# Low parts of the split weight tiles: from a split between VectorE and GpSimd to VectorE alone

## The chip, the cores and the metric

The kernel runs on all 8 cores of one Trainium2 chip. Every core computes its own 64 of the 512 tokens of the output, with the context that those tokens need, and no core talks to another. The metric is the time of one execution in device microseconds (us), which is the time of the slowest core; lower is better.

## What is computed

The reference is a two-layer decoder trunk in fp32 with model width 1024, 16 heads of 64, and a hidden width of 4096:

```python
def reference(x, ...):
    h = x
    for layer in range(2):
        if layer == 0:                       # forgetting attention, causal, decay c from a gate
            h = h + fox_attention(rmsnorm(h) * g, w_in, b_f, g_q, g_k, w_out)
        else:                                # shared keys and values, window of 128, sinks, bias
            k, v = shared_kv(h, g_kv, w_kv, g_k)
            h = h + swa_sink_attention(rmsnorm(h) * g, w_q, g_q, k, v, sinks, rel_bias, w_out)
        u = (rmsnorm(h) * g) @ w_up
        h = h + (square(relu(u))) @ w_down
    return h
```

## The kernel before

**Split products.** Everything up to the end of the first layer is multiplied as a sum of products of high and low parts. A weight tile `raw` is 128 x 2048 fp32 (1 MB). ScalarE copies it into `w_hi`, a tile of type fp32r (function `high`, L568), and then `w_lo = raw - w_hi` is made, also as fp32r (function `low`). TensorE multiplies activations with `w_hi` and with `w_lo` (L1243 to L1245, L1259 to L1261, L1279 and L1280, L1367 and L1368). The activations are split likewise (`xn_hl`, `k_hl`, `q_hl`, `o_hl`, `xg_hl`, `r_hl`). The second layer multiplies `raw` tiles in one pass (L1548) and needs no `low`.

**Who makes the low parts.** There are 48 split tiles. Tiles 0 and 1 come with the input in 8 chunks; the other 46 each have one `low` on VectorE (L831) and one on GpSimd (L489). `lo_columns(t)` cuts the 2048 columns: VectorE has the first 1408 in the 14 tiles of the first attention, 1920 in tiles `UA0` and `UA0 + 1`, and 1280 in the other 30; GpSimd has the rest (640, 128, 768). In the 8 input chunks VectorE makes columns 0 to 175 of the 272 of `first_lo` (L876), and GpSimd the other 96 (L495) and the 256 columns of the second tile (L497). VectorE counts on the semaphore `lo_dve` and GpSimd on `lo_pool`. TensorE waits for both ahead of a tile (`split_ready`), and so does SP ahead of the load that overwrites a `raw` slot (L428).

GpSimd also makes the low part of the keys of each pair of heads (`k_hl`, L511), the low part of the middle values of the first network (`r_hl`, L542), and a running sum of squares at the end of layer 1 (`w_sum`, L532).

**Order of the work.** Every engine has one hand-written queue, taken in order. The stages, with the times of the profiled execution:

- The start, to about 33 us: 8 input chunks. ScalarE makes the high parts, VectorE the low part of the activations (L862) and its share of the weights.
- The first attention, 73 to 190 us: 8 pairs of heads. In iteration `i` VectorE goes through `outs(i - 1)` (L969, L973), `qk_refine(i + 1)` (L836, L839), `maxima(i)` (L951), `qk_raw(i + 2)`, `qk_norm(i + 1)`, `sq_low(i + 2)` (L922), `low(i + 7)`, `probs_sum(i)` (L960, L962, L964), `o_low(i - 1)` and `q_low(i + 1)`. TensorE's order in iterations 0 to 4 is:

```python
                max_scores(i)
                queries(i + 2)
                scores(i)
                keys(i + 3, 0, 4)
                head_sums(i + 2)
                outputs(i)
                dens(i)
                keys(i + 3, 4, KC)
```

  `dens(i)` (L1362) multiplies `p_sum`, which VectorE's `probs_sum(i)` makes, and `outs(i)` on VectorE waits for it.
- The change to the first network, 185 to 207 us: the output projection, the residual sums, the split of the input, the tiles `UA0`, `UA0 + 1`, `UA0 + 2`.
- The first network, to 347 us: 16 up tiles and 16 down tiles, each 16 pairs of matmuls (L1367, L1368). Per up tile VectorE does L1084, L1086 and one `low`, GpSimd one `low` and L542.
- The second layer, to the end: 32 tiles of the second network are streamed (L1548).

Of the kernel before, what the change touches and what calls it, by code (L numbers as in the profile page):

```python
# [34 lines left out]
HEADS = 16  # L35
# [131 lines left out]
def build(nc, x, first, tiles, b_f, sinks_in, rel_bias, consts, pad, pad_window, out):  # L167
    with ExitStack() as ctx:
# [162 lines left out]
        def bank(b, c=0, n=512):  # L331
            return ps[:, 512 * b + c:512 * b + c + n]


        FIRST_LO = 176
        LAST = KC - 1
# [17 lines left out]
                             "negc_turned", "negc_t_ready"))  # L354
        first_hi_ready, first_lo_dve, first_lo_pool = (sem(n) for n in ("first_hi_ready", "first_lo_dve", "first_lo_pool"))
        w_hi_ready, lo_dve, lo_pool, tile_used = (sem(n) for n in ("w_hi_ready", "lo_dve", "lo_pool", "tile_used"))
        v_stored = sem("v_stored")
# [30 lines left out]

        def lo_columns(t):

            if t in (UA0, UA0 + 1):

                return 1920
            return 1408 if t < OA0 + 4 else 1280


        STARTS = 16 * 6
# [7 lines left out]
        def _(sp):  # L405
# [4 lines left out]
            def load(t):  # L410
# [5 lines left out]
                elif before is None and s == INPUT_SLOT:  # L416

                    sp.wait_ge(tile_used, KV0 + 1)
                elif before is None and BASE_SLOTS + LATE_SLOTS <= s < INPUT_SLOT:

                    sp.wait_ge(tile_used, SPLIT_TILES[RING_ORDER[(s - BASE_SLOTS - LATE_SLOTS) // 2]][-1] + 1)
                elif before is None and BASE_SLOTS <= s < INPUT_SLOT:

                    sp.wait_ge(o_lo_ready, PAIRS)
                elif before is not None and before < N_SPLIT:

                    sp.wait_ge(lo_dve, before + 1)
                    sp.wait_ge(lo_pool, before + 1)  # L428
                elif before is not None:

                    sp.wait_ge(tile_used, before + 1)
# [52 lines left out]
        def _(pool):  # L484
            G = nc.gpsimd
            def low(t):
                pool.wait_ge(w_hi_ready, t - 1)
                c = slice(lo_columns(t), TILE)
                G.tensor_tensor(w_lo[split_slot(t)][:, c], raw[raw_slot(t)][:, c], w_hi[split_slot(t)][:, c].bitcast(F32),  # L489
                                ALU.subtract).then_inc(lo_pool, 1)  # L490

            for k in range(KC):
                pool.wait_ge(first_hi_ready, k + 1)
                c = slice(FIRST_LO, NV + HEADS)
                G.tensor_tensor(first_lo[:, k, c], w_first[:, k, c], first_hi[:, k, c].bitcast(F32), ALU.subtract)  # L495
                c = slice(NV * k, NV * k + NV)
                ins = G.tensor_tensor(w_lo[split_slot(1)][:, c], w_second[:, k, :], w_hi[split_slot(1)][:, c].bitcast(F32), ALU.subtract)  # L497
                if k < LAST:
                    ins.then_inc(first_lo_pool, 1)
                else:  # L500
                    ins.then_inc(lo_pool, 2)
            pool.wait_ge(lo_pool, 2)
            pool.wait_ge(x_added, KC // 2)
            G.memset(g_ones[:], 1.0).then_inc(ones_ready, 1)
            for t in range(2, AHEAD):
                low(t)

            def k_low(i):
# [6 lines left out]
            pool.wait_ge(k_lo_ready, 1)  # L515
            for i in range(PAIRS):
                low(i + AHEAD)
                if i + 1 < PAIRS:

                    pool.wait_ge(den_done, i + 1)  # L520
                    k_low(i + 1)
            low(OA0 + 3)
            low(UA0)

# [8 lines left out]

            for t in range(UA0 + 1, N_SPLIT):
                low(t)
                if t >= DA0 + 6 and t % 2 == DA0 % 2:
                    window_add((t - DA0 - 6) // 2)
                j = t - UA0 - RING
                if 0 <= j < FC // 2:

                    pool.wait_ge(r_hi_ready, j + 1)
                    G.tensor_tensor(r_hl[:, 2 * j:2 * j + 2, W:2 * W], up_sq[:, j % 2],  # L542
                                    r_hl[:, 2 * j:2 * j + 2, 0:W].bitcast(F32), ALU.subtract).then_inc(r_lo_ready, 1)

            for c in range(KC - 3, KC):
                window_add(c)
# [278 lines left out]
        def _(dve):  # L825
            V = nc.vector

            def low(t):
                dve.wait_ge(w_hi_ready, t - 1)
                c = slice(0, lo_columns(t))  # L830
                V.tensor_tensor(w_lo[split_slot(t)][:, c], raw[raw_slot(t)][:, c], w_hi[split_slot(t)][:, c].bitcast(F32),  # L831
                                ALU.subtract).then_inc(lo_dve, 1)
# [39 lines left out]
            for k in range(KC):  # L872
                x_low(k)
                dve.wait_ge(first_hi_ready, k + 1)
                c = slice(0, FIRST_LO)
                ins = V.tensor_tensor(first_lo[:, k, c], w_first[:, k, c], first_hi[:, k, c].bitcast(F32), ALU.subtract)  # L876
                if k < LAST:
# [354 lines left out]
        def _(pe):  # L1232
# [5 lines left out]
            def split_ready(t):  # L1238
                pe.wait_ge(lo_dve, t + 1)
                pe.wait_ge(lo_pool, t + 1)  # L1240

# [139 lines left out]
            for k in range(KC):  # L1381
# [8 lines left out]
                if k < LAST:  # L1390
                    pe.wait_ge(first_lo_dve, k + 1)
                    pe.wait_ge(first_lo_pool, k + 1)
                else:
# [379 lines left out]
```

## Time and profile before

| what | us |
|---|---|
| three executions, median (lowest to highest) | 447.32 (446.04 to 447.57) |
| the profiled execution | 448.32 |
| its span on core 5, the slowest | 446.5 |
| the spans of the other cores | 440.5 to 445.9 |
| TensorE busy, core 5 | 433.4 |
| VectorE, ScalarE, GpSimd busy, core 5 | 284.1, 223.1, 173.7 |

A span runs from a core's first to its last instruction. The profile page and all rows are of core 5, with times in us from the start of the span. A row of a timeline has the start, the length, the engine (PE is TensorE, PEld its weight load, DVE VectorE, ACT ScalarE, POOL GpSimd), the line of the code, and the operation with what it writes and reads. What stands in brackets is the idle time of the engine just before, and what ended it.

### The profile page before, as it was taken

How to read it: one execution, taken by the hardware profiler on the slowest of the kernel's cores; microseconds unless marked ns; L12 is line 12 of the kernel's file. 1: busy time of each engine (PE TensorE's matmuls, PEld its weight loads, DVE VectorE, ACT ScalarE, POOL GpSimd, SP SyncE). 2: the span in 40 equal slices, each digit the busy share in tenths (PEclk: the TensorE clock that was granted, in tenths of full speed). 3: DMA queues.
4: the chain of work that ended last, by engine and by line, in shares of the span. 5: the costliest groups of instructions: out<-in, count | busy, mean ns of one | idle time of the engine just before them, and what ended most of it. 6: DMA issues, size and time to landing. Idle time of an engine off the chain costs nothing.

```text
span 446.5 us, 7287 instructions; the slowest of 8 cores (440.5 to 446.5 us)
## 1 busy us (share of the span) xinstructions
PE 433.4 (97%) x2930; PEld 357.2 (80%) x2930; DVE 284.1 (64%) x438; ACT 223.1 (50%) x384; POOL 173.7 (39%) x100
## 2 busy tenths in 40 slices
PE   5999999999999999998999999999999999999997
PEld 4988998788877998988999999999999675433332
DVE  2789656898898876698999977545662354211100
ACT  4945534886678725675877767345350134110000
POOL 2741521212332022304899999776774300000000
PEclk9999999999999999999999999999999999999999
DMA  7946773316333122299976676668967999999994
GB/s 199 318 144 170 283 221 158 141 54 161 142 142 143 54 89 96 94 286 322 353 266 227 244 250 222 219 243 251 359 249 241 307 342 343 338 342 346 343 346 183
DMA packets 17857, 103.04 MB, mean 231 GB/s; under 512 B 2032, under 2 KB 4224, under 8 KB 6688
## 3 DMA queue, kind: packets, MB, share of 16 engines
q1 hardware_dynamic: 17792, 102.57, 67.9%
q8 instruction: 23, 0.38, 0.3%
q14 instruction: 10, 0.08, 0.0%
q10 hardware_dynamic: 32, 0.02, 0.0%
HBM read 102.26 MB, written 0.31 MB: 230 GB/s over the span
## 4 chain that ended last, share of the span: by engine, by line
PE 89%; DVE 6%; ACT 2%; DMA 1%; issue 1%; POOL 0%; DVEq 0%; ACTq 0%
PE ps L1367 23%; PE ps L1548 14%; PE ps L1368 10%; PE ps L1243 4%; PE ps L1244 3%; PE ps L1245 3%; PE ps L1279 3%; PE ps L1259 3%; PE ps L1331 3%; PE ps L1260 3%; PE ps L1261 3%; PE ps L1354 2%; DVE w_lo L831 2%; PE ps L1620 2%; PE ps L1344 1%; DMA first_in<-first 1%
## 5 line engine op out<-in xcount | busy, mean ns | idle before, releaser
L489 POOL TENSOR_TENSOR w_lo<-raw,w_hi 128x768 fp32r<-128x768 f32 (+2 forms) x46 | 120.8, 2628 | 77.9 <-ACT w_hi L568 77.9
L568 ACT ACTIVATE w_hi<-raw 128x2048 fp32r<-128x2048 f32 x46 | 87.8, 1913 | 38.4 <-PE ps L1368 32.0
L831 DVE TENSOR_TENSOR w_lo<-raw,w_hi 128x1280 fp32r<-128x1280 f32 (+2 forms) x46 | 83.0, 1806 | 29.2 <-ACT w_hi L568 29.1
L1367 PE MATMUL ps<-xg_hl,w_hi 128*128 128x384 f32 x256 | 74.8, 365 | 2.5 <-DVE w_lo L831 1.8
L1367 PE MATMUL ps<-r_hl,w_hi 128*128 128x384 f32 x256 | 74.3, 364 | 0.0
L1368 PE MATMUL ps<-r_hl,w_lo 128*128 128x192 f32 x256 | 64.4, 252 | 0.0
L1368 PE MATMUL ps<-xg_hl,w_lo 128*128 128x192 f32 x256 | 64.3, 251 | 0.0
L1367 PEld LDWEIGHTS ps<-xg_hl,w_hi 128*128 128x128 f32 x256 | 48.0, 188 | 3.5 <-DVE w_lo L831 2.3
L1368 PEld LDWEIGHTS ps<-r_hl,w_lo 128*128 128x128 f32 x256 | 48.9, 191 | 0.0
L1368 PEld LDWEIGHTS ps<-xg_hl,w_lo 128*128 128x128 f32 x256 | 48.9, 191 | 0.0
L1367 PEld LDWEIGHTS ps<-r_hl,w_hi 128*128 128x128 f32 x256 | 48.1, 188 | 0.0
L511 POOL TENSOR_TENSOR k_hl<-c_n,k_hl 128x512 fp32r<-128x512 f32 x8 | 10.5, 1315 | 73.1 <-PE ps L1362 73.1
L1548 PE MATMUL ps<-raw,xg_b 128*64 128x512 f32 x128 | 28.5, 595 | 0.0
L1548 PE MATMUL ps<-raw,r_b 128*64 128x512 f32 x128 | 28.0, 594 | 0.0
L1259 PE MATMUL ps<-w_hi,xn_hl 128*128 128x256 f32 x96 | 27.7, 288 | 0.0
L1260 PE MATMUL ps<-w_hi,xn_hl 128*128 128x256 f32 x96 | 27.1, 283 | 0.0
L1261 PE MATMUL ps<-w_lo,xn_hl 128*128 128x256 f32 x96 | 27.1, 283 | 0.0
L1243 PE MATMUL ps<-xn_hl,w_hi 128*128 128x512 f32 x64 | 25.9, 405 | 0.0
L1244 PE MATMUL ps<-xn_hl,w_hi 128*128 128x512 f32 x64 | 25.3, 395 | 0.0
L1245 PE MATMUL ps<-xn_hl,w_lo 128*128 128x512 f32 x64 | 25.2, 393 | 0.0
L542 POOL TENSOR_TENSOR r_hl<-up_sq,r_hl 128x384 fp32r<-128x384 f32 x16 | 21.1, 1316 | 5.8 <-ACT r_hl L729 5.8
L1548 PEld LDWEIGHTS ps<-raw,r_b 128*64 128x64 f32 x128 | 8.9, 137 | 17.6 <-issue 16.6
(259 smaller groups left out, 863.3 us busy)
## 6 DMA issues: line engine op xcount, KB each, us to landing
raw<-tiles SPq DMA_DIRECT2D x87, 1024.0 KB, 10.3
bias<-c_rows SPq DMA_DIRECT2D x8, 512.0 KB, 5.7
first_in<-first SPq DMA_DIRECT2D x7, 520.0 KB, 12.1
h<-x SPq DMA_DIRECT2D x1, 768.0 KB, 11.4
hk<-ext SPq DMA_DIRECT2D x2, 384.0 KB, 10.2
first_in<-first SPq DMA_DIRECT2D x1, 542.0 KB, 6.2
ctemp<-consts SPq DMA_DIRECT2D x1, 512.0 KB, 16.0
kept<-consts SPq DMA_DIRECT2D x1, 320.0 KB, 14.6
```

Source lines behind the costliest of these rows:

```text
L489: G.tensor_tensor(w_lo[split_slot(t)][:, c], raw[raw_slot(t)][:, c], w_hi[split_slot(t)][:, c].bitcast(F32), ALU.subtract).then_inc(lo_poo ...
L568: A(w_hi[split_slot(t)][:], raw[raw_slot(t)][:], ACT.Copy).then_inc(w_hi_ready, 1)
L831: V.tensor_tensor(w_lo[split_slot(t)][:, c], raw[raw_slot(t)][:, c], w_hi[split_slot(t)][:, c].bitcast(F32), ALU.subtract).then_inc(lo_dve, 1)
L1243: mm(dst, st_hi, mv_hi, start=start, stop=False)
L1244: mm(dst, st_hi, mv_lo, start=False, stop=False)
L1245: return mm(dst, st_lo, mv_hi, start=False, stop=stop)
L1259: mm(dst, xn_hi[:, k, tok], wh[:, k, :], start=k == 0, stop=False)
L1260: mm(dst, xn_lo[:, k, tok], wh[:, k, :], start=False, stop=False)
L1261: ins = mm(dst, xn_hi[:, k, tok], wl[:, k, :], start=False, stop=k == KC - 1)
L1367: mm(dst, st_hi, mv, start=start, stop=False)
L1368: return mm(dst[:, 0:W], st_lo, mv[:, 0:W], start=False, stop=stop)
L1548: ins = mm(ps[OWN * half:OWN * half + OWN, 512 * dst_bank:512 * dst_bank + 512], st, w[:, 512 * half:512 * half + 512], start=start, stop= ...
```

## The change

VectorE's `low` takes all 2048 columns, and it takes over GpSimd's two subtractions of every input chunk. GpSimd has no `low` any more, and the semaphores `lo_pool` and `first_lo_pool` go, with the waits on them. GpSimd's queue then holds the keys' low parts, the middle values' low parts, and the window's sums, in this order, with the same waits of their own.

```diff
                     sp.wait_ge(lo_dve, before + 1)
-                    sp.wait_ge(lo_pool, before + 1)
...
         @block.gpsimd
...
-            def low(t):
-                pool.wait_ge(w_hi_ready, t - 1)
-                c = slice(lo_columns(t), TILE)
-                G.tensor_tensor(w_lo[split_slot(t)][:, c], raw[raw_slot(t)][:, c], w_hi[split_slot(t)][:, c].bitcast(F32),
-                                ALU.subtract).then_inc(lo_pool, 1)
...
             k_low(0)
             pool.wait_ge(k_lo_ready, 1)
-            for i in range(PAIRS):
-                low(i + AHEAD)
-                if i + 1 < PAIRS:
-
-                    pool.wait_ge(den_done, i + 1)
-                    k_low(i + 1)
-            low(OA0 + 3)
-            low(UA0)
+            for i in range(PAIRS - 1):
+                pool.wait_ge(den_done, i + 1)
+                k_low(i + 1)
...
-            for t in range(UA0 + 1, N_SPLIT):
-                low(t)
-                if t >= DA0 + 6 and t % 2 == DA0 % 2:
-                    window_add((t - DA0 - 6) // 2)
-                j = t - UA0 - RING
-                if 0 <= j < FC // 2:
-
-                    pool.wait_ge(r_hi_ready, j + 1)
-                    G.tensor_tensor(r_hl[:, 2 * j:2 * j + 2, W:2 * W], up_sq[:, j % 2],
-                                    r_hl[:, 2 * j:2 * j + 2, 0:W].bitcast(F32), ALU.subtract).then_inc(r_lo_ready, 1)
-
-            for c in range(KC - 3, KC):
+            for j in range(FC // 2):
+                pool.wait_ge(r_hi_ready, j + 1)
+                G.tensor_tensor(r_hl[:, 2 * j:2 * j + 2, W:2 * W], up_sq[:, j % 2],
+                                r_hl[:, 2 * j:2 * j + 2, 0:W].bitcast(F32), ALU.subtract).then_inc(r_lo_ready, 1)
+            for c in range(KC):
                 window_add(c)
...
             def low(t):
                 dve.wait_ge(w_hi_ready, t - 1)
-                c = slice(0, lo_columns(t))
-                V.tensor_tensor(w_lo[split_slot(t)][:, c], raw[raw_slot(t)][:, c], w_hi[split_slot(t)][:, c].bitcast(F32),
+                V.tensor_tensor(w_lo[split_slot(t)][:], raw[raw_slot(t)][:], w_hi[split_slot(t)][:].bitcast(F32),
                                 ALU.subtract).then_inc(lo_dve, 1)
...
                 dve.wait_ge(first_hi_ready, k + 1)
-                c = slice(0, FIRST_LO)
-                ins = V.tensor_tensor(first_lo[:, k, c], w_first[:, k, c], first_hi[:, k, c].bitcast(F32), ALU.subtract)
+                V.tensor_tensor(first_lo[:, k, :], w_first[:, k, :], first_hi[:, k, :].bitcast(F32), ALU.subtract)
+                c = slice(NV * k, NV * k + NV)
+                ins = V.tensor_tensor(w_lo[split_slot(1)][:, c], w_second[:, k, :], w_hi[split_slot(1)][:, c].bitcast(F32), ALU.subtract)
...
             def split_ready(t):
                 pe.wait_ge(lo_dve, t + 1)
-                pe.wait_ge(lo_pool, t + 1)
```

VectorE's queue at the first input chunk, before and with the change (L862 and L819 are the same operation, the low part of the activations; L876 and L832 write `first_lo`):

```order
L862 SCALAR_TENSOR_TENSOR xn_hl<-first_in,xn_hl 128x512
L876 TENSOR_TENSOR first_lo<-first_in,first_hi 128x176
L862 SCALAR_TENSOR_TENSOR xn_hl<-first_in,xn_hl 128x512
L876 TENSOR_TENSOR first_lo<-first_in,first_hi 128x176
...
L819 SCALAR_TENSOR_TENSOR xn_hl<-first_in,xn_hl 128x512
L832 TENSOR_TENSOR first_lo<-first_in,first_hi 128x272
L834 TENSOR_TENSOR w_lo_102<-first_in,w_hi_97 128x256
L819 SCALAR_TENSOR_TENSOR xn_hl<-first_in,xn_hl 128x512
L832 TENSOR_TENSOR first_lo<-first_in,first_hi 128x272
L834 TENSOR_TENSOR w_lo_102<-first_in,w_hi_97 128x256
```

Each chunk gets a third VectorE instruction, and the second is 96 columns longer.

VectorE's queue in iteration 2 of the attention, from `sq_low(4)` to `outs(2)`, before and with the change:

```order
L922 TENSOR_TENSOR c_lo<-c_sq,c_hi_room 128x704
L831 TENSOR_TENSOR w_lo_101<-raw_79,w_hi_96 128x1408
L960 TENSOR_TENSOR p_sum<-p_t 128x384
L962 TENSOR_TENSOR p_sum<-p_sum,p_t 128x384
L964 TENSOR_TENSOR p_sum<-p_sum,p_t 128x2x128
...
L880 TENSOR_TENSOR c_lo<-c_sq,c_hi_room 128x704
L788 TENSOR_TENSOR w_lo_101<-raw_79,w_hi_96 128x2048
L918 TENSOR_TENSOR p_sum<-p_t 128x384
L920 TENSOR_TENSOR p_sum<-p_sum,p_t 128x384
L922 TENSOR_TENSOR p_sum<-p_sum,p_t 128x2x128
```

The order is the same; the `low` in it, which stands ahead of the three sums of `p_sum`, is 640 columns longer.

VectorE's queue from tile `UA0 + 1` to `UA0 + 3`, before and with the change (`n_sq` is the fold of the squares for the norm):

```order
L831 TENSOR_TENSOR w_lo_101<-raw_79,w_hi_96 128x1920
L848 TENSOR_TENSOR n_sq<-n_sq 128x768
L848 TENSOR_TENSOR n_sq<-n_sq 128x384
L848 TENSOR_TENSOR n_sq<-n_sq 128x192
L831 TENSOR_TENSOR w_lo_102<-raw_80,w_hi_97 128x1280
...
L788 TENSOR_TENSOR w_lo_101<-raw_79,w_hi_96 128x2048
L805 TENSOR_TENSOR n_sq<-n_sq 128x768
L805 TENSOR_TENSOR n_sq<-n_sq 128x384
L805 TENSOR_TENSOR n_sq<-n_sq 128x192
L788 TENSOR_TENSOR w_lo_102<-raw_80,w_hi_97 128x2048
```

Here too the order stays, and the two `low` are longer by 128 and by 768 columns.

## Rows read from the trace of the kernel before

**Rows 1.** The page: busy time by engine; the chain that ended last, by engine.

```profile
PE 433.4 (97%) x2930; PEld 357.2 (80%) x2930; DVE 284.1 (64%) x438; ACT 223.1 (50%) x384; POOL 173.7 (39%) x100
PE 89%; DVE 6%; ACT 2%; DMA 1%; issue 1%; POOL 0%; DVEq 0%; ACTq 0%
```

**Rows 2.** Waits of TensorE: who for whom, us in total, times, longest.

```profile
PE ps L1367 <- DVE w_lo L831: 1.8, 2, 1.3
PEld ps L1362 <- DVE p_sum L964: 1.1, 5, 0.2
PEld ps L1548 <- DMA raw<-tiles: 1.0, 2, 0.7
```

**Rows 3.** Timeline of the first input chunk: start, length, instruction.

```profile
8.43 0.33 DVE L876 TENSOR_TENSOR first_lo<-first_in,first_hi 128x176 fp32r<-128x176 f32 x1
8.97 0.73 POOL L497 TENSOR_TENSOR w_lo<-first_in,w_hi 128x256 fp32r<-128x256 f32 x1
9.84 0.56 PE L1398 MATMUL ps<-first_hi,xn_hl 128*128 128x272 f32 x1 [3.61 <-POOL w_lo L497]
```

**Rows 4.** Timeline of VectorE and GpSimd in the first network.

```profile
209.66 0.56 DVE L1086 SCALAR_TENSOR_TENSOR up_sum<-up_sum,n_y 128x384 f32<-128x384 f32 x1
...
239.77 3.10 POOL L489 TENSOR_TENSOR w_lo<-raw,w_hi 128x768 fp32r<-128x768 f32 x1
241.66 1.63 DVE L1086 SCALAR_TENSOR_TENSOR up_sum<-up_sum,n_y 128x384 f32<-128x384 f32 x1
242.84 1.33 POOL L542 TENSOR_TENSOR r_hl<-up_sq,r_hl 128x384 fp32r<-128x384 f32 x1
243.21 2.30 DVE L831 TENSOR_TENSOR w_lo<-raw,w_hi 128x1280 fp32r<-128x1280 f32 x1
```

**Rows 5.** Busy time in a stretch of the first network: PE, PEld, DVE, ACT, POOL, clock, DMA.

```profile
222.00:280.00 58.00, 58.00 (x401) 58.00 (x401) 51.71 (x39) 42.11 (x51) 56.52 (x28) 1.00 0.69 238
```

**Rows 6.** Timeline of attention, from the end of iteration 1 to that of 2.

```profile
98.16 0.20 PEld L1362 LDWEIGHTS ps<-p_sum,kept 128*64 128x64 f32 x4 [0.23 <-DVE p_sum L964]
...
101.41 2.24 POOL L489 TENSOR_TENSOR w_lo<-raw,w_hi 128x640 fp32r<-128x640 f32 x1 [1.30 <-ACT w_hi L568]
...
109.04 1.62 DVE L831 TENSOR_TENSOR w_lo<-raw,w_hi 128x1408 fp32r<-128x1408 f32 x1
110.61 0.56 DVE L960 TENSOR_TENSOR p_sum<-p_t 128x384 f32<-128x384 f32 x1
...
112.28 0.20 PEld L1362 LDWEIGHTS ps<-p_sum,kept 128*64 128x64 f32 x4 [0.22 <-DVE p_sum L964]
```

**Rows 7.** Timeline of VectorE in attention, iteration 6, and after iteration 7.

```profile
170.10 0.56 DVE L960 TENSOR_TENSOR p_sum<-p_t 128x384 f32<-128x384 f32 x1 [0.59 <-ACT p_t L660]
...
185.16 1.62 DVE L831 TENSOR_TENSOR w_lo<-raw,w_hi 128x1408 fp32r<-128x1408 f32 x1 [0.19 <-ACT w_hi L568]
...
188.87 0.36 DVE L978 TENSOR_TENSOR o_hl<-o_f,o_hl 128x192 fp32r<-128x192 f32 x1 [0.43 <-ACT o_hl L666]
189.15 2.15 DVE L831 TENSOR_TENSOR w_lo<-raw,w_hi 128x1920 fp32r<-128x1920 f32 x1
```

**Rows 8.** Timeline of TensorE and GpSimd, 200 to 207 us.

```profile
200.60 0.44 PE L1367 MATMUL ps<-xg_hl,w_hi 128*128 128x384 f32 x1 [0.49 <-DVE w_lo L831]
205.24 0.51 PE L1511 MATMUL ps<-n_sq,kept 128*128 128x192 f32 x2
207.03 0.45 PE L1367 MATMUL ps<-xg_hl,w_hi 128*128 128x384 f32 x1 [1.28 <-DVE w_lo L831]
...
201.66 3.96 POOL L489 TENSOR_TENSOR w_lo<-raw,w_hi 128x768 fp32r<-128x768 f32 x2 [4.88 <-ACT w_hi L568]
```

**Rows 9.** The chain that ended last, 200 to 207 us: start, us, what.

```profile
200.55 0.88 DVE n_sq L848
...
202.04 1.89 DVE n_sq L848
203.94 3.05 DVE w_lo L831
```

More of the change, by code:

```diff
@@ L332, in bank @@
             return ps[:, 512 * b + c:512 * b + c + n]
-        FIRST_LO = 176
         LAST = KC - 1
@@ L354, in build @@
                              "negc_turned", "negc_t_ready"))
-        first_hi_ready, first_lo_dve, first_lo_pool = (sem(n) for n in ("first_hi_ready", "first_lo_dve", "first_lo_pool"))
-        w_hi_ready, lo_dve, lo_pool, tile_used = (sem(n) for n in ("w_hi_ready", "lo_dve", "lo_pool", "tile_used"))
+        first_hi_ready, first_lo_dve = sem("first_hi_ready"), sem("first_lo_dve")
+        w_hi_ready, lo_dve, tile_used = (sem(n) for n in ("w_hi_ready", "lo_dve", "tile_used"))
         v_stored = sem("v_stored")
@@ L387, in build @@
             sem(n) for n in ("ub_scaled", "r_nat_ready", "r_turned", "r_b_ready", "out_ready", "out_stored"))
[L389 to L394, printed above, removed]
         STARTS = 16 * 6
@@ L485, in _ @@
             G = nc.gpsimd
-            def low(t):
-                pool.wait_ge(w_hi_ready, t - 1)
-                c = slice(lo_columns(t), TILE)
-                G.tensor_tensor(w_lo[split_slot(t)][:, c], raw[raw_slot(t)][:, c], w_hi[split_slot(t)][:, c].bitcast(F32),
-                                ALU.subtract).then_inc(lo_pool, 1)
[L492 to L502, printed above, removed]
             pool.wait_ge(x_added, KC // 2)
             G.memset(g_ones[:], 1.0).then_inc(ones_ready, 1)
-            for t in range(2, AHEAD):
-                low(t)
             def k_low(i):
@@ L532, in window_add @@
                     G.tensor_tensor(w_sum[:], before, w_sq[:, c % 2, :], ALU.add).then_inc(w_added, 1)
-            for t in range(UA0 + 1, N_SPLIT):
-                low(t)
-                if t >= DA0 + 6 and t % 2 == DA0 % 2:
-                    window_add((t - DA0 - 6) // 2)
-                j = t - UA0 - RING
-                if 0 <= j < FC // 2:
-                    pool.wait_ge(r_hi_ready, j + 1)
-                    G.tensor_tensor(r_hl[:, 2 * j:2 * j + 2, W:2 * W], up_sq[:, j % 2],
-                                    r_hl[:, 2 * j:2 * j + 2, 0:W].bitcast(F32), ALU.subtract).then_inc(r_lo_ready, 1)
-            for c in range(KC - 3, KC):
+            for j in range(FC // 2):
[3 more added lines that the diff above has]
+            for c in range(KC):
                 window_add(c)
@@ L1391, in _ @@
                     pe.wait_ge(first_lo_dve, k + 1)
-                    pe.wait_ge(first_lo_pool, k + 1)
                 else:
```

## The prediction

> **What bounds the kernel now.** I read the page first. TensorE is busy for 433.4 of 446.5 us and holds 89% of the chain that ended last, VectorE 6% [rows 1]. So the change can only matter where TensorE waits, or comes to wait, for a low part. The waits of TensorE name the places: two of 1.8 us in total for a `low` of VectorE, five of 0.2 us each (on the weight load) for `p_sum`, which follows a `low` on VectorE [rows 2], and one of 3.6 us at the first input chunk, which ends with GpSimd's share of it [rows 3]. The timelines then tell how much room there is around each.
>
> VectorE and GpSimd hold each other up. The same VectorE instruction L1086 takes 0.56 us when GpSimd is idle, and 1.63 us when it begins at 241.66 under a GpSimd subtraction that ends at 242.87; its own 0.4 to 0.5 us comes after that [rows 4]. The next `low` of 1280 columns begins at 243.21 under GpSimd's L542 and takes 2.30 us [rows 4]. In the first network GpSimd is busy 56.52 of 58 us, and TensorE still 58 of 58 at a granted clock of 1.00 [rows 5], so there the mutual waits are hidden.
>
> **What VectorE's longer instructions cost.** Alone, 1408 columns take 1.62 us [rows 6] and 1920 take 2.15 [rows 7], which is 1.035 ns a column. 2048 columns are then 2.15 + 128 x 1.035 ns = 2.28 us: 0.66 more than 1408 and 0.13 more than 1920. In proportion to 1408 columns it would be 2.36 (0.74 more), my upper end.
>
> **The start: -0.5 us.** TensorE begins the first chunk at 9.84, 0.14 after GpSimd's L497 ends at 9.70 [rows 3]. With the change VectorE begins `first_lo` at 8.43 as before. Its 272 columns take 0.33 + 96 x 1.035 ns = 0.43, and the 256 columns after it 0.41, with the 0.08 by which neighbours overlap taken off once: the end is at 9.19, 0.5 before 9.70. Later chunks put 0.5 us more on VectorE each. TensorE, with 17 matmuls a chunk, is behind VectorE from the second one on, which covers that; were it not behind, each chunk would cost the 0.5. All that follows on TensorE's queue moves up by 0.5, as nothing else waits there until the attention. The bounds are -0.5 and 0 (another wait takes over).
>
> **Attention, iterations 0 to 4: +3.3 us.** Here I expect the loss. In iteration 2 the `low` runs from 109.04, the sums of `p_sum` begin at 110.61 right behind it, and the weight load of `dens` at 112.28 has waited 0.22 us for them [rows 6]. TensorE has nothing else ahead of `dens`. The five waits [rows 2] are iterations 0 to 4, 14.1 us apart (98.16 to 112.28 [rows 6]), so there is no cover for a longer `low`: each costs TensorE the full 0.66. The delay isn't made good in the next iteration, because `outs(i)` and all of VectorE's queue behind it wait for `dens(i)`: 5 x 0.66 = 3.3 us. GpSimd's share is no help to remove: it runs at 101.41 to 103.65 [rows 6], over 5 us ahead of VectorE's part of the same tile, in time that TensorE doesn't wait for. In iteration 6 the sums waited 0.59 us for ScalarE [rows 7], which covers all but 0.07 of the 0.66, and TensorE comes to `dens` later still; in iterations 5 and 7 the room is larger. These three add nothing; were that cover gone, each would add 0.66. The bounds are 0 (a cover that I don't see) and 5 x 0.74 = 3.7.
>
> **The change to the first network: -0.4 us.** From 185.16 on VectorE is the chain. The tile at 185.16 is 0.66 longer and `UA0` at 189.15 is 0.13 longer [rows 7], so the `low` of `UA0 + 1` begins 0.79 later, and with its own 0.13 TensorE begins this tile 0.92 later than 200.60 [rows 8], at 201.52. It takes until 205.24 for it and about 0.5 for L1511 [rows 8], so it could begin `UA0 + 2` 5.15 us on, at 206.67. VectorE meanwhile folds `n_sq`, from 200.55 + 0.92 = 201.47. The last step of the fold took 1.89 us for 192 columns [rows 9] under GpSimd's subtraction of 201.66 [rows 8], where an equal one takes 0.36 [rows 7]. It begins 1.49 after the first [rows 9], at 202.96, and ends at 203.32. The `low` of `UA0 + 2`, 3.05 us for 1280 columns under GpSimd [rows 9], takes 2.28 for 2048 without it and ends at 205.60, before TensorE needs it. So TensorE begins at 206.67 and not at 207.03 [rows 8], 0.4 earlier. The upper bound is +0.9, if the 3.05 and the 1.89 stay.
>
> The Trainium skill (SBUF — State Buffer, section "Who interferes with whom") says that a VectorE instruction with two SBUF inputs and a GpSimd instruction that reads SBUF exclude each other for a whole instruction. By that rule the trace agrees: 1.63 us against 0.56.
>
> **The first network: 0.** Per up tile VectorE will have 0.56 for L1086 [rows 4], as much for L1084, whose tile has the same size, and 2.28: 3.4 us, and at most one wait behind GpSimd's L542, whose 1.33 us [rows 4] already hold a wait; that is 4.7 at the very most, against TensorE's 4.64 for a tile (200.60 to 205.24 [rows 8]). A `low` there is made two tiles ahead of its use. What hides it is TensorE's own 100% [rows 5]; should it be uncovered, it costs the excess over 4.64 in each of 14 tiles. Down tiles have less on VectorE. GpSimd's remaining work loses only its queue ahead of it, and the window's sums stay behind values that come late.
>
> **SP's queue: 0.** In attention `raw` slots come free 0.66 later, four tiles ahead of use. In the network they come free when VectorE ends instead of GpSimd, which is earlier. TensorE waited 1.0 us in two places for loads at the end [rows 2]; I count none of it as gained.
>
> **The sum.** -0.5 + 3.3 - 0.4 = +2.4 us. The profiled execution would go from 448.32 to 450.7. It lies 1.0 above the median of the runs, 447.32, so for the median I say 449.7. A measurement of this kernel can tell 0.3% (1.3 us) from no change, so "slower" begins at 448.7 and "faster" ends at 446.0.
>
> **Rivals.**
> - *VectorE's longer `low` is hidden in attention.* Then only -0.5 and -0.4 are left: 446.4, no change that can be told. For it: the two engines stand in line for one another [rows 4], so a split of a tile may save little to begin with. Against it: in attention GpSimd's share is made at another time, and `dens` already waits [rows 6]. Chance 0.12.
>
>   The rule of the Trainium skill above, taken for every tile, speaks for this rival: halves that exclude each other cost as much as the whole, and the sum would be -0.9 instead of +2.4.
> - *Faster, by earlier loads.* If attention costs nothing and the `raw` slots that come free earlier in the first network also fill the second network's stream sooner, TensorE's 1.0 us of waits for loads [rows 2] goes too: 445.4. The point from which it decides is the end of the `low` in the down tiles: VectorE alone has to end before GpSimd's share did. Against it: TensorE is late, not the loads, over nearly all of the stream. Chance 0.08.
> - *VectorE becomes the bound of the up tiles.* If it stands behind GpSimd twice in a tile, 3.4 + 2 x 1.33 = 6.1 us against 4.64, for 14 tiles: +20 us, 467. Against it: GpSimd has only one instruction a tile left. Chance 0.04.
> - *The change doesn't do what it says*: the queues show that it does; no chance given.
>
> **How the numbers follow.** My forecast has 0.76; its own range is 448.3 (one term of the attention covered) to 451.4 (+3.7, with nothing gained at the start or in the transition), both with the runs' spread. The range of 447.2 to 451.4 reaches toward the first rival and leaves out the others. Slower is nine tenths of the forecast and the last rival, 0.72; the same is the first rival and the forecast's low end, 0.20; faster is 0.08.
>
> **What would show it.** TensorE's first matmul of the input at about 9.3. `low` of 128x2048 at 2.28 us in attention. The wait of `dens` for `p_sum` up from 0.2 to about 0.9 us, five times, and iterations 14.8 us apart where they were 14.1. The third step of the fold at 0.36 us, and no wait of TensorE ahead of `UA0 + 2`. L1086 mostly at 0.56. The attention step is wrong if the iterations stay 14.1 us apart; the whole is wrong if TensorE waits in the first network.

## The result

| kernel | median us (lowest to highest, runs) |
|---|---|
| before | 447.59 (446.04 to 448.69, 8) |
| changed | 449.90 (448.78 to 450.67, 8) |

The ratio is 1.005, with a 95% interval of 1.0037 to 1.0063: 2.3 us slower, where 449.7 had been forecast. The time came out as the sum had it. Its terms did not all do so: the attention's loss is there, the gain at the start is there in part, the gain in the transition is larger than forecast, and a slower pace of TensorE in the first network, on four cores instead of two, takes some of it back.

In the changed kernel's trace core 6 is the slowest, with a span of 447.1 us. Lines have moved: L788 is `low` (L831 before), L1319 `dens` (L1362), L918, L920 and L922 the sums of `p_sum`, L1044 the old L1086, L501 the old L542, L1324 and L1325 the network's matmuls (L1367, L1368), L1354 the first matmul of the input (L1398). The page gives busy time by engine, its chain that ended last, and the group of `low`:

```profile
PE 432.1 (97%) x2930; PEld 356.8 (80%) x2930; DVE 283.3 (63%) x446; ACT 222.2 (50%) x384; POOL 61.0 (14%) x38
...
PE 79%; DVE 10%; DMA 4%; ACT 2%; SPq 2%; issue 1%; DVEq 0%; ACTq 0%
...
L788 DVE TENSOR_TENSOR w_lo<-raw,w_hi 128x2048 fp32r<-128x2048 f32 x46 | 105.2, 2289 | 30.9 <-ACT w_hi L526 30.9
```

VectorE makes all the low parts and is busy no longer than before, 283.3 us against 284.1 [rows 1]. What it took over is paid for by what it no longer waits on GpSimd: L1044 takes 618 ns in the mean where it took 1283. VectorE's busy time says nothing of the loss; the waits of TensorE do (core 6; the first two rows are the matmuls', the last the weight loads'):

```profile
PE ps L1319 <- DVE p_sum L922: 3.0, 5, 0.6
...
PE ps L1369 <- DVE ext_sb L947: 1.4, 1, 1.4
...
PEld ps L1319 <- DVE p_sum L922: 4.2, 5, 0.8
```

The five waits of `dens` rose from 1.1 to 4.2 us [rows 2]: 0.62 each, where 0.66 had been forecast. The same place of iteration 2 as in [rows 6], VectorE alone:

```profile
108.03 0.89 DVE L880 TENSOR_TENSOR c_lo<-c_sq,c_hi_room 128x704 fp32r<-128x704 f32 x1 [0.69 <-ACT c_hi_room L582]
108.84 2.28 DVE L788 TENSOR_TENSOR w_lo<-raw,w_hi 128x2048 fp32r<-128x2048 f32 x1
```

The `low` takes the 2.28 us of the forecast, and the sums stand behind it. Iterations 0 to 4 are 14.74 us apart (14.12 before).

In the transition, VectorE on the same core:

```profile
200.80 2.29 DVE L788 TENSOR_TENSOR w_lo<-raw,w_hi 128x2048 fp32r<-128x2048 f32 x1
203.00 1.94 DVE L805 TENSOR_TENSOR n_sq<-n_sq 128x768 f32<-128x768 f32 x3
204.86 4.49 DVE L788 TENSOR_TENSOR w_lo<-raw,w_hi 128x2048 fp32r<-128x2048 f32 x2
```

The three steps of the fold take 1.94 us together, and two whole `low` 4.49; in [rows 9] one step alone had 1.89 and one `low` of 1280 columns 3.05. No wait is left ahead of `UA0 + 2`. The stretch of the first network that [rows 5] show, with the same columns:

```profile
222.00:280.00 58.00, 58.00 (x402) 58.00 (x401) 44.12 (x39) 41.63 (x51) 27.52 (x13) 1.00 0.75 242
```

VectorE has room, 44.12 of 58 us, and TensorE still fills the stretch. Now GpSimd is the one that is held up:

```profile
212.62 1.02 POOL L501 TENSOR_TENSOR r_hl<-up_sq,r_hl 128x384 fp32r<-128x384 f32 x1 [35.67 <-ACT r_hl L687]
215.76 2.16 POOL L501 TENSOR_TENSOR r_hl<-up_sq,r_hl 128x384 fp32r<-128x384 f32 x1 [2.13 <-ACT r_hl L687]
```

The first L501 has no `low` beside it and takes 1.02 us; the second begins inside VectorE's `low` of 214.75 to 217.04 and takes 2.16. The rule that VectorE with two SBUF inputs and a GpSimd instruction that reads SBUF exclude each other (the Trainium skill, SBUF — State Buffer, "Who interferes with whom") agrees with this row too.

**Where the time went, by stage.** A core's start depends on when its first input chunk lands (4.4 to 7.5 us in these traces), so the stages are counted from VectorE's first instruction on that chunk. Each number is the mean of the 8 cores of one profiled execution; "network" runs from the matmul of the norm's sum (L1511 before) to the first matmul of the second layer's keys (L1557), and "rest" from there to the end of TensorE's last matmul.

| kernel | landing to first `dens` | first to last `dens` | to the norm's sum | network | rest |
|---|---|---|---|---|---|
| before | 76.45 | 101.78 | 19.45 | 139.72 | 96.89 |
| changed | 77.21 | 104.25 | 20.36 | 138.19 | 96.53 |
| attention alone | 77.67 | 104.25 | 20.07 | 139.09 | 97.60 |
| start and network | 76.66 | 101.76 | 19.69 | 138.86 | 97.92 |
| start alone | 76.61 | 101.79 | 19.49 | 139.69 | 97.45 |
| network alone | 77.00 | 101.79 | 19.66 | 138.86 | 97.12 |

The changed row minus the first is +0.8 +2.5 +0.9 -1.5 -0.4 = +2.3 us. Iteration 0 lies in the first column, so its share of the attention's loss does too. That column scatters most: the cores of one kernel lie 1.3 to 3.4 us apart in it. The network column hides two levels: before, six cores have 139.1 and two have 141.6; changed, four have 136.8 or 136.9 and four have 139.5 or 139.6. The last two comparisons below were made where the granted clock of several cores was 0.95 to 0.98, also for the kernel before (457.9 to 462.7 us); of them I use mostly lengths of single stages.

### The profile page after: what moved, and what is told of

Same layout as the page of the kernel before. It is cut to its first block, busy times and chain, and to the rows that moved or that the text cites. A ratio compares the mean times of both kernels' runs of the same rounds, so it can differ in the third digit from the quotient of the medians.

```text
span 447.1 us, 7168 instructions; the slowest of 8 cores (442.2 to 447.1 us)
## 1 busy us (share of the span) xinstructions
PE 432.1 (97%) x2930; PEld 356.8 (80%) x2930; DVE 283.3 (63%) x446; ACT 222.2 (50%) x384; POOL 61.0 (14%) x38
## 4 chain that ended last, share of the span: by engine, by line
PE 79%; DVE 10%; DMA 4%; ACT 2%; SPq 2%; issue 1%; DVEq 0%; ACTq 0%
PE ps L1324 25%; PE ps L1504 14%; PE ps L1325 11%; DMA padw<-pad_window 4%; DVE w_lo L788 4%; PE ps L1216 3%; PE ps L1236 3%; PE ps L1217 3%; PE ps L1218 3%; PE ps L1200 2%; PE ps L1201 2%; PE ps L1202 2%; PE ps L1576 2%; PE ps L1269 1%; PE ps L1237 1%
## 5 line engine op out<-in xcount | busy, mean ns | idle before, releaser
L788 DVE TENSOR_TENSOR w_lo<-raw,w_hi 128x2048 fp32r<-128x2048 f32 x46 | 105.2, 2289 | 30.9 <-ACT w_hi L526 30.9
L1324 PE MATMUL ps<-xg_hl,w_hi 128*128 128x384 f32 x256 | 74.7, 365 | 1.9 <-DVE xg_hl L1017 1.3
L1324 PE MATMUL ps<-r_hl,w_hi 128*128 128x384 f32 x256 | 74.3, 364 | 0.0
L1325 PE MATMUL ps<-r_hl,w_lo 128*128 128x192 f32 x256 | 64.4, 252 | 0.0
L1325 PE MATMUL ps<-xg_hl,w_lo 128*128 128x192 f32 x256 | 64.3, 251 | 0.0
L1324 PEld LDWEIGHTS ps<-xg_hl,w_hi 128*128 128x128 f32 x256 | 48.1, 188 | 2.6 <-DVE xg_hl L1017 1.2
L1325 PEld LDWEIGHTS ps<-r_hl,w_lo 128*128 128x128 f32 x256 | 48.9, 191 | 0.0
L1325 PEld LDWEIGHTS ps<-xg_hl,w_lo 128*128 128x128 f32 x256 | 48.9, 191 | 0.0
L1324 PEld LDWEIGHTS ps<-r_hl,w_hi 128*128 128x128 f32 x256 | 48.1, 188 | 0.0
L501 POOL TENSOR_TENSOR r_hl<-up_sq,r_hl 128x384 fp32r<-128x384 f32 x16 | 32.6, 2037 | 69.2 <-ACT r_hl L687 69.2
L1216 PE MATMUL ps<-w_hi,xn_hl 128*128 128x256 f32 x96 | 28.4, 295 | 0.0
L1217 PE MATMUL ps<-w_hi,xn_hl 128*128 128x256 f32 x96 | 27.9, 290 | 0.0
L600 ACT ACTIVATE diag<-kept,neg_max 128x128 fp32r<-128x128 f32 (+1 forms) x32 | 10.3, 369 | 25.5 <-DVE neg_max L909 25.5
```

Of the source, the lines that this page charges most:

```text
L788: V.tensor_tensor(w_lo[split_slot(t)][:], raw[raw_slot(t)][:], w_hi[split_slot(t)][:].bitcast(F32), ALU.subtract).then_inc(lo_dve, 1)
L1216: mm(dst, xn_hi[:, k, tok], wh[:, k, :], start=k == 0, stop=False)
L1217: mm(dst, xn_lo[:, k, tok], wh[:, k, :], start=False, stop=False)
L1324: mm(dst, st_hi, mv, start=start, stop=False)
L1325: return mm(dst[:, 0:W], st_lo, mv[:, 0:W], start=False, stop=stop)
```

## The experiments

A measured ratio is the time over that of the kernel before, taken in the same session.

**One part of the change at a time.** In the kernel before, `lo_columns` gives VectorE the whole tile in one stage only, and GpSimd and the waits for it skip those tiles:

```diff
         def lo_columns(t):
-            if t in (UA0, UA0 + 1):
-                return 1920
-            return 1408 if t < OA0 + 4 else 1280
+            if t < OA0 + 4:
+                return TILE
+            return 1920 if t in (UA0, UA0 + 1) else 1280
```

> The kernel before, in which only the 14 tiles of the first attention (2 to OA0 + 3) get their whole low part from VectorE; the start and the network tiles stay split as before. My theory (the longer low of VectorE stands ahead of the sums of p_sum, and TensorE has no cover for it in iterations 0 to 4) expects +3.3 us: ratio 1.007, iterations 14.75 us apart where they were 14.1, and a wait of the weight load of dens near 0.85 us each, five times. Rival A (the loss of the whole change comes from the start and from the change to the network, and attention hides the longer low) expects 1.000 and iterations 14.1 us apart. GpSimd's part still present elsewhere should change nothing of it.

Measured: 1.0079 (1.006 to 1.0098), +3.5 us. Intervals of iterations 0 to 4: 14.74 us. TensorE's weight load on core 0:

```profile
PEld ps L1367 <- DVE p_sum L968: 4.2, 5, 0.8
```

Here L1367 is `dens`. The attention alone costs more than the whole change does, so the other parts give something back. Rival A is out.

The complement (whole tiles from `UA0` on and in the input chunks, 1408 columns in attention):

> The complement: the input chunks and all network tiles from VectorE alone as in the change, the attention's 14 tiles split at 1408 columns as before. My theory expects the two other terms of the sum alone, -0.9 us (ratio 0.998), iterations 14.1 us apart, and no wait of TensorE ahead of UA0 + 2. Rival A expects the whole +2.4 us here (1.005). Should the start be worth nothing, -0.4 us (0.999).

Measured: 0.9965 (0.9945 to 0.9984), -1.6 us; intervals 14.12 us. The sign is right, and the size nearly twice the forecast. The parts add up to what the whole does: 3.5 - 1.6 = +1.9 us, within the intervals of 2.3.

The input chunks alone (GpSimd's two subtractions of each chunk moved to VectorE):

> The kernel before, in which only the 8 input chunks get their low parts from VectorE alone. My theory expects -0.5 us (0.999), which by the time alone can't be told from nothing; in the trace the first matmul of the input comes 0.5 us sooner after the landing of the first chunk. Rival B (VectorE's 0.5 us more for each chunk makes the work behind the chunks on its queue late, since the changed kernel's profile has TensorE waiting 1.4 us for ext_sb where it waited 0.5, and new 0.7 us for v_r) expects 0 to +1 us: the time from the first matmul of the input to the first dens grows by 0.5 to 1 us.

Measured: 0.9994 (0.9981 to 1.0007), -0.3 us, whose interval holds both 0 and the forecast. TensorE's first matmuls of chunks 0 and 1 in the kernel before on core 3, where the first chunk landed at 7.0 us:

```profile
9.80 0.56 PE L1398 MATMUL ps<-first_hi,xn_hl 128*128 128x272 f32 x1 [3.57 <-POOL w_lo L497]
10.62 0.43 PE L1398 MATMUL ps<-first_hi,xn_hl 128*128 128x272 f32 x1
...
14.31 0.31 PE L1398 MATMUL ps<-first_hi,xn_hl 128*128 128x272 f32 x1
14.71 0.29 PE L1398 MATMUL ps<-first_hi,xn_hl 128*128 128x272 f32 x1
```

and with the chunks on VectorE, same core, landing at 7.1 us:

```profile
9.39 0.57 PE L1391 MATMUL ps<-first_hi,xn_hl 128*128 128x272 f32 x1 [3.16 <-DVE w_lo L869]
10.21 0.43 PE L1391 MATMUL ps<-first_hi,xn_hl 128*128 128x272 f32 x1
...
14.00 0.31 PE L1391 MATMUL ps<-first_hi,xn_hl 128*128 128x272 f32 x1
14.40 0.29 PE L1391 MATMUL ps<-first_hi,xn_hl 128*128 128x272 f32 x1
```

From the landing, the first matmul comes 0.5 us sooner, as forecast (2.3 against 2.8 us). After its idle time TensorE goes through the first chunk slowly, and the earlier begin is in part spent there: blocks of three matmuls are 0.68 us apart there (9.76 to 10.44 in this run) and 0.38 in the second chunk, though the granted clock of both stretches is 1.00 in the kernel before. How long that lasts differs from core to core: over the ten profiles taken at the full clock, the second chunk begins 5.4 to 7.5 us after the landing where the chunks are split, and 4.9 to 7.0 where VectorE makes them alone. Both ends are 0.5 sooner, but one core compared with one says little.

So do two profiles. To the first `dens` this pair shows no gain: 76.61 against 76.45 us in the mean, with cores up to 1.5 us apart. All ten profiles together show one. Up to the first matmul of the scores (L1312 before), some 10 us ahead of the first `dens`, it is 66.13 us from the landing in the mean of the 40 cores with the split start and 65.78 in the 40 with the chunks on VectorE: 0.35 sooner, give or take 0.3. On cores whose input landed after 5.5 us it is 0.6 (66.35 and 65.76, give or take 0.3), on the others 0.1 (65.90 and 65.80, give or take 0.5). The `low` of tile 2, ahead of the scores too, is whole in one of the five split kernels and in three of the others; among kernels that have it short, the cores that landed late are 0.5 apart (66.39 and 65.89). So a gain is there, about 0.35 in the mean; of the growth by 0.5 to 1 us from the first matmul to the first `dens` that Rival B expects, these profiles show 0.15 in the mean up to the scores, and 0.4 on the cores that landed early.

The network's tiles alone (`return 1408 if t < OA0 + 4 else TILE`, start split):

> The kernel before, in which only the tiles of the first network (UA0 on) get their whole low part from VectorE; start and attention stay split. My theory expects -0.3 to -0.9 us (0.998 to 0.9993; the low of OA0 + 3 is short here, so UA0 + 1 is only 0.26 us later than before): no wait of TensorE ahead of UA0 + 2, L1086 mostly at 0.56 us, and TensorE busy throughout the network as before. Rival C (VectorE's busier queue makes the network's tiles late) expects +1 us or more, with waits of TensorE for w_lo in the up tiles.

Measured: 0.9969 (0.9955 to 0.9983), -1.4 us, beyond the forecast. The 0.2 us more ahead of the norm's sum are as worked out (19.66 against 19.45). The network itself is shorter by 2.2 us on the cores at its faster level (136.86 against 139.10). By the starts of the matmuls, all of it lies at two tiles. `UA0 + 2` begins 0.21 us after the matmul of the norm's sum where it began 1.79 after it, so 1.6 sooner; the idle row that I had counted said 1.28. The other is a second wait, ahead of `UA0 + 4`, which I had not counted. In the trace of before on core 4 (0.31 on core 5):

```profile
213.44 0.41 PE L1367 MATMUL ps<-xg_hl,w_hi 128*128 128x384 f32 x1 [0.47 <-issue]
```

and GpSimd on the same core:

```profile
210.19 3.15 POOL L489 TENSOR_TENSOR w_lo<-raw,w_hi 128x768 fp32r<-128x768 f32 x1 [1.15 <-ACT w_hi L568]
```

GpSimd's part of this tile ends at 213.34, 0.10 ahead of TensorE; VectorE's part was done at 211.64. With whole tiles on VectorE the wait is gone, and `UA0 + 4` begins 4.55 us after `UA0 + 3` where it was 5.18: 0.6 sooner. Rival C is out: TensorE has no wait in the up tiles.

**Where on VectorE's queue the work stands.** The theory says that the loss is what stands ahead of the sums, not how much VectorE has to do. In the changed kernel:

```diff
-                low(i + AHEAD)
+                low_first(i + AHEAD)     # columns 0 to 1407
                 probs_sum(i)
                 if 0 < i < PAIRS - 2:
                     o_low(i - 1)
                 if i + 1 < PAIRS:
                     q_low(i + 1)
+                low_second(i + AHEAD)    # columns 1408 to 2047
```

> The changed kernel, in which VectorE makes the low part of an attention tile in two pieces: columns 0 to 1407 where the whole stood, ahead of the sums of p_sum, and columns 1408 to 2047 behind q_low. VectorE's work stays the same (and one fixed cost more); only 0.66 us of it is moved to behind the sums. My theory (the length of what stands ahead of the sums is the loss) expects iterations 14.1 to 14.3 us apart, and about -3 us against the changed kernel: ratio to the kernel before 0.998 (between 0.9965 and 1.000). A rival (VectorE has too much to do in an iteration, wherever it stands: its busy time plus its waits fill the 14.1 us) expects iterations 14.7 us apart and 1.005.

Measured: 1.0097 (1.0078 to 1.0115), the opposite of the forecast, with intervals of 14.12 to 14.20 us in iterations 0 to 4, which were exactly the forecast. The loss begins with one new wait, in the last iteration (core 3; the interval between the last two `dens` is 18.51 us where it was 12.23):

```profile
PE ps L1336 <- DVE w_lo L799: 3.5, 1, 3.5
```

```profile
178.55 1.62 DVE L794 TENSOR_TENSOR w_lo<-raw,w_hi 128x1408 fp32r<-128x1408 f32 x1
...
182.79 0.56 DVE L929 TENSOR_TENSOR p_sum<-p_t 128x384 f32<-128x384 f32 x1 [2.62 <-ACT p_t L618]
...
184.32 0.82 DVE L799 TENSOR_TENSOR w_lo<-raw,w_hi 128x640 fp32r<-128x640 f32 x1
```

The second piece (L799) of tile `OA0 + 2` stands behind sums that wait 2.62 us for ScalarE, and TensorE needs this tile before it gets to `outputs(7)`. The wait is 3.48 or 3.49 us on all eight cores, but only core 6 lost no more than about that (15.89 us). On the seven others the granted clock fell to 0.50 (1.2 GHz) behind it, and the last interval is 17.4 to 18.7. Core 3 (the stretch, its length, busy time and instructions of PE, PEld, DVE, ACT and POOL, the granted clock, DMA):

```profile
184.00:186.00 2.00, 0.81 (x3) 0.81 (x4) 2.00 (x3) 2.00 (x2) 0.00 (x0) 0.56 0.00 0
186.00:188.00 2.00, 2.00 (x10) 2.00 (x9) 1.34 (x1) 0.36 (x1) 0.00 (x0) 0.50 0.24 49
188.00:190.00 2.00, 2.00 (x12) 1.56 (x12) 0.00 (x0) 0.00 (x0) 0.00 (x0) 0.50 0.98 365
190.00:192.00 2.00, 2.00 (x19) 1.42 (x16) 0.12 (x1) 0.00 (x0) 0.00 (x0) 0.73 1.00 414
```

So of the 6.3 us that this core lost there, 3.5 is the wait, and most of the rest is the clock that fell after it. The mistake was to move the piece in iterations whose `low` is not in the way. The other edit puts the whole `low` behind `q_low` in iterations 0 to 4:

> The changed kernel, in which the whole low of iterations 0 to 4 stands behind q_low, and so behind the sums of p_sum. The sums can then begin only when ScalarE has made p_t (110.38 us in iteration 2, where the low begins at 108.84 now), so VectorE idles 1.5 us ahead of them and the whole low of 2.28 us falls between them and outs. By my theory the wait of dens goes (0.85 to about 0.1 us), but outs comes some 1.5 us late behind it, which the idle time ahead of the maxima (0.8 us in that iteration) covers only in part: iterations 14.3 to 15 us apart, ratio 0.999 to 1.006. A rival (only the wait of dens counts) expects what the two pieces give, 0.998.

Measured: 1.0123 (1.0104 to 1.0143); intervals of 15.41 and then 15.68 us, worse than the forecast. Iteration 2 on VectorE, core 2:

```profile
109.24 0.89 DVE L880 TENSOR_TENSOR c_lo<-c_sq,c_hi_room 128x704 fp32r<-128x704 f32 x1 [0.70 <-ACT c_hi_room L582]
111.63 0.56 DVE L918 TENSOR_TENSOR p_sum<-p_t 128x384 f32<-128x384 f32 x1 [1.49 <-ACT p_t L618]
...
113.70 2.29 DVE L788 TENSOR_TENSOR w_lo<-raw,w_hi 128x2048 fp32r<-128x2048 f32 x1
115.90 1.35 DVE L927 RECIPROCAL den<-ps 128x192 f32<-128x192 f32 x1
```

The idle 1.49 us is what was foreseen; that `outs` then comes at 115.90, with no idle time of VectorE ahead of it, is the price. The rival that only the wait of `dens` counts is out.

**How much room the attention has.** The network on VectorE, and in attention VectorE's share cut to 1152 columns:

> Start split as before, network tiles from VectorE alone, and in the attention VectorE's share cut from 1408 to 1152 columns (GpSimd has 896). My theory expects the wait of dens to fall with it, 0.2 us five times to near 0, so up to -1.1 us beyond the run with only the network changed (0.9969): 0.9945, iterations 13.9 us apart. If p_t sets the begin of the sums (it is ready 0.2 us ahead of them before the change) the gain ends at 0.2 us an iteration. A rival (GpSimd's longer share meets VectorE's instructions and holds them up) expects 0.997 to 1.002 and longer VectorE instructions between 101 and 105 us.

Measured: 0.9975 (0.9962 to 0.9988), no better than with 1408 columns; intervals still 14.12 us. Iteration 2 on core 3:

```profile
109.03 1.35 DVE L833 TENSOR_TENSOR w_lo<-raw,w_hi 128x1152 fp32r<-128x1152 f32 x1
...
110.60 0.56 DVE L962 TENSOR_TENSOR p_sum<-p_t 128x384 f32<-128x384 f32 x1 [0.22 <-ACT p_t L662]
...
112.27 0.20 PEld L1365 LDWEIGHTS ps<-p_sum,kept 128*64 128x64 f32 x4 [0.22 <-DVE p_sum L966]
```

The sums begin where they began with 1408 columns, now because `p_t` is late, and `dens` waits the same 0.22 us. At 1408 columns the `low` and ScalarE's `p_t` end together: below, nothing is won, and above, the longer `low` costs nearly its full length (0.62 us an interval for 0.66).

**The two paces of the network.** This was not in the prediction. By the starts of the matmuls with `w_hi`, a pair of matmuls of the network takes 0.2844 us on some cores and 0.2900 on others, from about the third tile to the last one, with a granted clock of 1.00 for both. Over the 470 or so pairs from there on that is 2.6 us, about the distance between the levels above (2.5 before, 2.7 changed). The groups of one stretch, 230 to 290 us, core 1 of the changed kernel and then core 6; behind the bar stand the busy time and the mean length of one, and busy time over count gives the pace, 0.285 and 0.291 us:

```profile
L1324 PE MATMUL ps<-xg_hl,w_hi 128*128 128x384 f32 x141 | 40.2, 359 | 0.0
```

```profile
L1324 PE MATMUL ps<-xg_hl,w_hi 128*128 128x384 f32 x149 | 43.3, 364 | 0.0
```

More cores had the slow pace in kernels without a wait ahead of `UA0 + 2`, so I put one back:

```diff
                 t = UA0 + j
-                split_ready(t)
+                split_ready(UA0 + 3 if j == 2 else t)
```

> The run with only the network changed, in which TensorE waits ahead of UA0 + 2 for the low part of UA0 + 3 too, so that a wait of some 1 to 2 us stands again where the kernel before had 1.28. In the profiles so far the matmul pairs of the network run at one of two paces on each core (0.2845 or 0.2900 us a pair, the whole network 2.7 us apart, granted clock 1.00 for both): 4 of 24 cores at the slower one in the three kernels with that wait, 15 or 16 of 24 in the three without it. If the wait decides the pace, at most 2 of 8 cores are at 0.2900 here, and the time is within 0.5 us of the run without the wait (0.997); if it is chance, 4 to 6 of 8 cores are, and the wait costs its full 1 to 2 us (1.000).

Measured: 0.9961 (0.9946 to 0.9975), 0.0008 below the same kernel without the wait, which the intervals can't tell apart. One of 8 cores has the slow pace, seven are at 138.2 or 138.3 us for the network. The wait is there (core 0):

```profile
206.57 0.44 PE L1370 MATMUL ps<-xg_hl,w_hi 128*128 128x384 f32 x1 [1.11 <-DVE w_lo L833]
```

A wait of TensorE of 1.1 us cost nothing that can be told. The two pieces were then tried in iterations 0 to 4 alone, and the wait in the changed kernel:

> The two pieces in iterations 0 to 4 alone; iterations 5 to 7 have the whole low ahead of the sums, as in the changed kernel. In the run with two pieces in all eight, the intervals between dens were 14.2 us up to iteration 4 (14.74 in the changed kernel), and the last one was 18.5 or 15.9 where it is 12.2 in the changed kernel, with one wait of TensorE of 3.5 us for the second piece. By my theory of that loss (the second piece of iteration 7's tile stands behind sums that wait for p_t, and TensorE needs it before that) the last interval is 12.2 here, the intervals of iterations 0 to 4 stay 14.2, and the time is 2 to 3 us below the changed kernel: ratio to the kernel before 0.999 (0.9965 to 1.001). Should the last interval stay above 15, the cause is another.

> The changed kernel, in which TensorE waits ahead of UA0 + 2 for the low part of UA0 + 3 too. Counted over the profiles so far, 5 of 32 cores run the network at 0.2900 us a pair in the kernels with a wait ahead of UA0 + 2, and 32 of 48 in those without. If that wait decides the pace, at most 2 of 8 cores are at 0.2900 here; the slowest core wins 2.7 us and pays 1.4 for the wait: ratio to the kernel before 1.002 (1.000 to 1.004) where the changed kernel has 1.005. If the wait has no part in it, 4 to 6 of 8 cores are at 0.2900 and the ratio is 1.008.

Neither gives a ratio, as in both four cores ran at a clock of 0.95 to 0.96. The stages of the first: intervals of 14.13, 14.22, 14.20 and 14.22 us and a last one of 12.32, so 102.0 us from the first to the last `dens` where the changed kernel has 104.25. That settles the miss of the two pieces in all iterations. The second had one core at 0.2900 and seven at 0.2844, but so had the first, which has no such wait.

> The same kernel as in the run with the two pieces in iterations 0 to 4 alone, whose comparison was disturbed. The intervals of iterations 0 to 4 are 14.2 us, the last is 12.2, and the time is 2 to 3 us below the changed kernel: ratio to the kernel before 0.999 (0.9965 to 1.001).

> That kernel with TensorE's wait ahead of UA0 + 2 for the low part of UA0 + 3. If the wait decides the pace of the network, at most 2 of 8 cores are at 0.2900 us a pair, the slowest core wins 2.7 us and pays 1.4: a ratio 0.001 to 0.003 below that of the same kernel without the wait. If the pace has nothing to do with it, 4 to 6 of 8 cores are at 0.2900, and the ratio is 0.003 above.

Measured: 0.9929 (0.9886 to 0.9972) and 0.9992 (0.9952 to 1.0032). The intervals are wide, since the clock came and went on most cores: core 3 of the first had a granted clock of 0.82 in 210 to 220 us. The stages agree with one another: 102.05 and 102.01 us from the first to the last `dens`, and 20.3 and 20.4 to the norm's sum. Against the changed kernel, that is the 2.2 us expected of the two pieces. Three cores were at 0.2900 without the wait and two with it. The wait brought no gain in time here; by the medians it lost.

Over all profiles, 36 of 64 cores were at the slow pace in the kernels without a wait ahead of `UA0 + 2`, and 8 of 48 in those with one. Of the first ten kernels in the order of this document (both given ones and the first eight experiments) it is 32 of 48 and 5 of 32; of the four whose clock was disturbed, 4 of 16 and 3 of 16. So the wait and the pace go together at the full clock, and what sets the pace stays open.

## Why the prediction was right, and where its steps were not

- **The longer `low`:** 2.28 us forecast, 2.28 and 2.29 in the trace.
- **The attention, +3.3 us:** right in kind and size. The wait rose by 0.62 us where 0.66 was forecast: intervals of 14.74 against 14.12, so +3.1 us, and +3.5 (2.7 to 4.4) for the part alone. From the begin of the `low` to that of the sums it is 2.21 us (108.84 to 111.05) where it was 1.57 [rows 6], 0.64 more; what took the last 0.02 isn't shown. Iterations 5 to 7 lost nothing (17.25, 15.6 and 12.2 us in both).
- **The start, -0.5 us:** right for the first matmul, and only in part for what follows. The step that did not hold is that "all that follows on TensorE's queue moves up by 0.5, as nothing else waits there until the attention". Over the ten profiles the first matmul of the scores comes 0.35 us sooner, 0.6 on cores whose input landed late and 0.1 on the others. On the latter TensorE is through the chunks sooner and then waits for VectorE: core 6, which landed at 4.6 and 4.7 us, waited 1.4 us for `ext_sb` where it had 0.8, and a new 0.7 us for `v_r`. The longer `low` of tile 2 stands ahead of `v_r`, and the chunks cost VectorE more. Either is enough: one core of the kernel with the attention alone, whose start is split, has both waits (0.77 and 1.40 us), and so have two of the complement, whose tile 2 is split (0.81 and 1.46 us for `v_r`). In the two profiles of the given kernels the landing to the first `dens` grew by 0.76 us, of which 0.62 is iteration 0, so that pair, taken for itself, shows +0.1.
- **The transition, -0.4 us:** right in its path and mis-sized. The 0.92 us later was 0.9 (19.45 to 20.36). The gain was not 1.28 but 2.2 us at equal pace: 1.6 ahead of `UA0 + 2`, where I had put about 0.5 us for L1511 between the tiles and TensorE takes 0.21 from the one to the other, and 0.6 at the wait for GpSimd's part of `UA0 + 4`, which I had passed over. So the term was -1.3.
- **The first network, 0:** no wait came, and VectorE is busy 44.12 of 58 us. But the slow pace, on four cores instead of two, costs 2.7 us on each of them, 0.7 in the mean of the eight; core 6, the slowest, is one. TensorE's 100% of busy time [rows 5] could not show this.
- **SP's queue, 0:** nothing seen against it. Waits for loads in the second layer come and go from core to core. In the complement two cores that left the network at 341.2 us took 101.5 and 99.2 us for the rest instead of 96.4 to 97.9, core 6 with 4.0 us of such waits; but core 2 of the same run left at 341.1 and took 96.4. What decides it isn't shown.

So 2.4 forecast and 2.3 measured agree in part by luck. In the mean of the cores it was +3.1 for the attention, about -0.4 instead of -0.5 at the start, and -1.3 instead of -0.4 in the transition, of which the pace took back 0.7: +2.1, near the 2.3 (1.7 to 2.8) of the runs. Two errors of 0.9 and 0.7 us went opposite ways. The rival that attention hides the longer `low` is refuted by the part alone; the rule of the Trainium skill on exclusion (SBUF — State Buffer, "Who interferes with whom") holds in the network, where giving VectorE the whole tiles won 1.4 us. In attention it does not make the halves stand in line, as GpSimd's runs over 5 us ahead of VectorE's; the VectorE instruction beside it is as long without it (the square root's refinement, L839 before, 0.89 us in iteration 2 of both kernels).

The best version that was measured at the full clock keeps the split in attention and at the start, gives the network's tiles to VectorE, and leaves TensorE a wait ahead of `UA0 + 2`: 0.9961 of the kernel before, and so faster than both. Without that wait it is 0.9969, and with the input chunks on VectorE too, still without the wait, 0.9965; the intervals can't tell these three apart.

## What to carry to other kernels

A split of one operation between VectorE and GpSimd is worth what the helper does at another time: where both halves run together, give the whole to VectorE, and where the helper's half runs earlier, in idle time, keep it. Before moving work along an in-order queue, look at the two things that bound the next instruction: here `low` and `p_t` ended together at 1408 columns, so that 1152 won nothing, 2048 lost 0.62 us an iteration, and 640 columns placed behind the sums cost 0.1. Move it only in the iterations where it stands in the way; the same edit in the last iteration cost a wait of 3.5 us, and with the clock that fell behind it over 6 us on one core (18.51 against 12.23). And before a term of half a microsecond is called absent, look at more than one profile a side where the cores of one kernel already differ by more than that.

## What the hardware showed that was not expected

- TensorE's matmul pairs in the first network ran at 0.2844 or 0.2900 us for over 130 us on end, at a granted clock of 1.00 either way. In each of the two given kernels the slowest core had the slow one.
- On cores whose input landed early, two waits close together could be followed by a lower granted clock. In the changed kernel on core 6, after waits of 0.71 and 1.40 us (29.68 and 31.68), the clock was (the stretch, its length, TensorE's busy time and instructions, the granted clock, DMA):

```profile
31.00:32.00 1.00, 0.32 (x3) 1.00 0.00 0
32.00:33.00 1.00, 1.00 (x8) 0.61 0.57 90
33.00:34.00 1.00, 1.00 (x7) 0.50 0.63 172
34.00:35.00 1.00, 1.00 (x6) 0.50 0.97 410
35.00:36.00 1.00, 1.00 (x8) 0.68 0.95 395
36.00:37.00 1.00, 1.00 (x11) 1.00 0.79 263
```

That is the level of 1.2 GHz (0.50) for over 2 us. This core took 78.5 us from the landing to the first `dens`; core 5, with 0.17 and 1.40 us of waiting and no drop, took 76.7. Where the attention alone was changed, one core showed the same (79.1 us, with waits of 0.77 and 1.40), and in the complement two did. After the single wait of 3.5 us of the two pieces, the clock fell to 0.50 on seven cores of eight, and stayed at 1.00 on core 6.
- GpSimd's instruction is the one that waits when VectorE's is long: L501 went from 1.33 us in [rows 4] to 1.89 and 2.16, and nobody waited for it.
